# Expert blocks of 32 rows in four lanes, every expert loaded once and copied to its other lanes

## The edit

Blocks have 32 rows, and a turn has four lanes of one block each. An expert with more than 32 rows gets two, three or four lanes of the same turn (with more than 128, two turns). Experts with several lanes are placed from the second turn on, and the first turn takes the first four experts that need one lane. Only the lowest lane of an expert is loaded; in each phase ScalarE copies into lane 1 and VectorE into lanes 2 and 3, always, from the lane that `own` names (it can be the lane itself). `wbuf` is now a ring of three phases of four 1 MB pieces, so that phase `ph` and phase `ph + 3` share a place. The rows of the first turn are gathered by a small product of their own; the product that sorts all rows (`gather(0)`, `gather(1)`) moves into the first turn, between its phases. The guess is experts 0 to 3 for the four lanes of the first turn. The table has seven columns per block and is made with blocks on partitions, then spread by a product with ones.

```diff
-SLOTS = 64
+SLOTS = 32
 NSUB = P // SLOTS
-MAXB = NE + (2 * T - NE) // SLOTS
-MAXP = -(-MAXB // NSUB)
-MINP = 2 * T // SLOTS // NSUB
+PHASES, RING = 6, 3
+MAXP = 16
+MINP = 2 * T // P
 TAB = 2
-NB = 2 * MAXP + NSUB
+NB = NSUB * (MAXP + 1)
+COLS = 7
 NPOS = 2 * T
...
+        def piece(l, i, ph, at):
+            if isinstance(i, int) and i == 0 and RING <= ph < RING + ASIDE[l]:
+                return aside[ph - RING][:, bass.ds(at, PIECE)]
+            return wbuf[:, bass.ds(at + ph % RING * NSUB * PIECE, PIECE)]
+        def loaded(eng, l, i, ph):
+            if isinstance(i, int) and i == 0 and RING <= ph < RING + ASIDE[l]:
+                eng.wait_ge(moe[l].aside[ph - RING], 2 * 16 * NSUB)
+            else:
+                more = 2 if ph < RING else 0 if ph < RING + ASIDE[l] else 1
+                eng.wait_ge(moe[l].landed[ph], (i + more) * (16 * NSUB))
...
                 sp.wait_ge(route_ready, l + 1)
+                def entries(col, turn, most):
+                    return [sp.value_load(tab[0:1, bass.ds(turn * NSUB + (j + TAB + col * NB), 1)], min_val=0, max_val=most)
+                            for j in range(NSUB)]
+                def load(ph, dst, ids, flags, landed):
+                    for j in range(NSUB):
+                        sp.dma_start(dst(j), experts_src(l)[ph // 2][bass.ds(ids[j] * P, P), (ph % 2) * PIECE:(ph % 2 + 1) * PIECE],
+                                     cond=(flags[j] > 0)).then_inc(landed, 16)
+                def into(ph, turn):
+                    ids, flags = turn
+                    load(ph, lambda j: ring(ph, j), ids, flags, m.landed[ph])
+                ids, wrong = entries(0, 0, NE - 1), entries(6, 0, 1)
+                for ph in range(RING):
+                    sp.wait_ge(m.landed[ph], 16 * NSUB)
+                    into(ph, (ids, wrong))
+                for n in range(ASIDE[l]):
+                    sp.wait_ge(m.aside[n], 16 * NSUB)
+                    load(RING + n, lambda j: aside[n][:, j * PIECE:(j + 1) * PIECE], ids, wrong, m.aside[n])
+                flags = entries(5, 0, 1)
+                for ph in range(RING + ASIDE[l], PHASES):
+                    sp.wait_ge(m.used[ph - RING], 1)
+                    into(ph, (ids, flags))
                 passes = sp.value_load(tab[0:1, 0:1], min_val=MINP, max_val=MAXP)
...
+                now = entries(0, 1, NE - 1), entries(5, 1, 1)
+                for ph in range(PHASES):
+                    if ph < RING:
+                        sp.wait_ge(m.used[ph if ph < ASIDE[l] else ph + RING], 1)
+                    else:
+                        sp.wait_ge(m.used[ph - RING], 2)
+                    into(ph, now)
+                with sp.Fori(2, passes) as turn:
+                    now = entries(0, turn, NE - 1), entries(5, turn, 1)
+                    for ph in range(PHASES):
+                        if ph < RING:
+                            sp.wait_ge(m.used[ph + RING], turn)
+                        else:
+                            sp.wait_ge(m.used[ph - RING], turn + 1)
+                        into(ph, now)
+                return sp.snap(passes)
...
                 def turn(i):
...
+                    own = act.value_load(tab[0:1, bass.ds(i * NSUB + (1 + TAB + 4 * NB), 1)], min_val=0, max_val=PIECE)
+                    def repeat(ph):
+                        loaded(act, l, i, ph)
+                        act.nop(nofuse=True)
+                        a.activation(piece(l, i, ph, PIECE), piece(l, i, ph, own), ACT.Copy).then_inc(m.lane1, 1)
+                    for ph in range(4):
+                        repeat(ph)
+                    act.wait_ge(m.used[1], i + 1)
                     act.wait_ge(m.hid, i + 1)
                     a.activation(sigb, ps[:, 4, :], ACT.Sigmoid).then_inc(m.sig, 1)
+                    if isinstance(i, int) and i == 0:
+                        for b in range(4):
+                            act.wait_ge(m.gath, b + 2)
+                            sorted_tokens(0, b)
                     if isinstance(i, int) and i == 1 and part is not None:
                         ada_back(part)
+                    repeat(4)
...
+                wide4 = [P, 4, NE]
+                incl, excl, widths = (spread4[:, i, :, :] for i in range(3))
+                link(v.tensor_tensor(over5[:, :, :], count.rearrange("p (o e) -> p o e", o=1).to_broadcast([P, 5, NE]),
+                                     thr[:, :].rearrange("p (c o) -> p c o", o=1).to_broadcast([P, 5, NE]), ALU.is_gt))
+                link(v.tensor_tensor(classes[:, :, :], over5[:, 1:5, :], over5[:, 0:4, :], ALU.subtract))
+                link(v.tensor_tensor(widths, classes[:, :, :],
+                                     width[:, :].rearrange("p (c o) -> p c o", o=1).to_broadcast(wide4), ALU.mult))
+                link(v.scalar_tensor_tensor(out=spread4[:, 2, 0, :], in0=over5[:, 0, :], scalar=2.0 * NSUB,
+                                            in1=spread4[:, 2, 0, :], op0=ALU.mult, op1=ALU.add))
+                link(v.tensor_tensor_scan(spread4[:, 0, :, :].rearrange("p c e -> p (c e)"), ones[:, :],
+                                          spread4[:, 2, :, :].rearrange("p c e -> p (c e)"), 0.0, ALU.mult, ALU.add))
+                link(v.tensor_tensor(excl, incl, widths, ALU.subtract))
...
+                link(v.tensor_reduce(place, classes[:, :, :].rearrange("p c e -> p e c"), AX.X, ALU.add))
...
+                chosen(gslot, place, float(SLOTS))
+                picks(route_ins, pick0, iota[:, 0:P], gslot, m.pick)
...
+                eid, there, begin, left, own, loads, wrong = (byblk[0:NB, i:i + 1] for i in range(COLS))
+                link(v.scalar_tensor_tensor(out=begin, in0=there, scalar=b32, in1=begin, op0=ALU.mult, op1=ALU.add))
+                link(v.scalar_tensor_tensor(out=left, in0=there, scalar=nb32, in1=left, op0=ALU.mult, op1=ALU.add))
+                link(v.tensor_scalar(own, own, turn0, 0.0, ALU.subtract, ALU.max))
+                link(v.scalar_tensor_tensor(out=loads, in0=own, scalar=lane, in1=there, op0=ALU.is_equal, op1=ALU.mult))
+                link(v.scalar_tensor_tensor(out=wrong, in0=eid, scalar=b, in1=loads, op0=ALU.not_equal, op1=ALU.mult))
...
                 def turn(i):
                     lk = Link(dve, m.link, i * EXPERT_LINKS + n0)
+                    own = [dve.value_load(tab[0:1, bass.ds(i * NSUB + (j + TAB + 4 * NB), 1)], min_val=0, max_val=j * PIECE)
+                           for j in (2, 3)]
+                    def repeat(ph):
+                        loaded(dve, l, i, ph)
+                        dve.nop(nofuse=True)
+                        v.tensor_copy(piece(l, i, ph, 2 * PIECE), piece(l, i, ph, own[0])).then_inc(m.lane23, 1)
+                        dve.wait_ge(m.lane23, (i * PHASES + ph) * 2 + 1)
+                        dve.nop(nofuse=True)
+                        v.tensor_copy(piece(l, i, ph, 3 * PIECE), piece(l, i, ph, own[1])).then_inc(m.lane23, 1)
+                    for ph in range(4):
+                        repeat(ph)
                     dve.wait_ge(m.sig, i + 1)
                     lk(v.tensor_tensor(hid, ps[:, 4, :], sigb, ALU.mult))
-                    dve.wait_ge(m.used[3], i + 2)
+                    dve.wait_ge(m.used[3], i + 1)
                     v.tensor_tensor(hid, hid, ps[:, 5, :], ALU.mult).then_inc(m.hid, 1)
...
-                    expert_tokens(i + 1)
+                    repeat(4)
+                    repeat(5)
                     if isinstance(i, int):
                         if part is not None:
                             ada_rows(part)
...
+                        dve.wait_ge(m.tables_mm, 2)
+                        link(v.tensor_copy(slotof[:, :, :], ps[:, 5, 0:2 * MAXP].rearrange("p (i n) -> p i n", i=2)))
                         link(v.tensor_scalar(slotof[:, 0, :], slotof[:, 0, :], 1.0, None, ALU.subtract))
...
+                pe.wait_ge(cols_ready, (7, 14)[l])
+                for k in range(DC):
+                    if k == DC // 2:
+                        pe.wait_ge(m.tables, 1)
+                        mm(ps[:, 3, 0:COLS * NB], ones[0:NB, :], expand[0:NB, :, :], start=True, stop=True, **kw).then_inc(m.tables_mm, 1)
+                    for a in range(TT):
+                        if k == 0:
+                            pe.wait_ge(m.pick, a + 1)
+                        last = mm(ps[:, 6 + k // 4, (k % 4) * P:(k % 4 + 1) * P], htok[:, a, k:D:DC],
+                                  pick0[:, a, :], start=(a == 0), stop=(a == TT - 1), **kw)
+                last.then_inc(m.gath, 1)
...
                 def turn(i):
-                    pe.wait_ge(m.xg, (i + 1) * NSUB)
+                    if isinstance(i, int) and i == 0:
+                        pe.wait_ge(m.xg, 2)
+                    else:
+                        pe.wait_ge(m.xg, i * NSUB + 2)
                     for ph in range(4):
                         bank, h = 4 + ph // 2, ph % 2
...
+                        pe.wait_ge(m.lane1, i * PHASES + ph + 1)
```

(97 more changed lines are left out.)

204 lines of the change are left out of this document (110 added, 94 removed).

## What the kernel has to compute

```python
glog = (ht @ wg + bg).astype(jnp.float32)
g_sel = jnp.argmax(glog, axis=-1).astype(jnp.int32)
elog = jnp.take_along_axis(elog_all, g_sel[:, None, None], axis=1)[:, 0]
top_v, top_i = lax.top_k(elog, TOP_K)                 # TOP_K = 2
gate_w = jax.nn.softmax(top_v, axis=-1) * p_g[:, None]
eid = (g_sel[:, None] * EXPERTS_PER_GROUP + top_i).reshape(-1)
...
def run_block(args):
    idx, e = args
    xb = ht_pad[idx]                                   # rows of one expert
    hid = jax.nn.silu(xb @ w_gate[e]) * (xb @ w_up[e]) # 1024 -> 512, twice
    return hid @ w_down[e]                             # 512 -> 1024
```

## The kernel as it stood

| | before |
|---|---|
| median of 3 runs | 1381.61 us (1381.52 to 1382.08) |
| profiled execution, its own time | 1383.36 us |
| its span | 1381.6 us |
| granted TensorE clock, mean | 0.966 |
| TensorE busy (PE) | 1241.6 us, 90% |
| VectorE (DVE) / ScalarE (ACT) / GpSimd (POOL) busy | 429.1 / 216.2 / 127.9 us |
| moved by DMA | 491.80 MB, mean 356 GB/s |
| chain of waits that ended last | PE 42%, DMA 40%, DVE 10% |

### Profiler output for the unedited kernel

How to read it: one execution, slowest core, us unless ns; L and a number is a source line. 1 busy time by engine, 2 the same in 40 slices (tenths; PEclk the granted TensorE clock), 3 DMA queues, 4 the chain that set the end, 5 groups by cost and what they waited for, 6 DMA issues and landing times.

```text
span 1381.6 us, 16484 instructions
## 1 busy us (share of the span) xinstructions
PE 1241.6 (90%) x5852; PEld 755.3 (55%) x5852; DVE 429.1 (31%) x771; ACT 216.2 (16%) x386; POOL 127.9 (9%) x163
## 2 busy tenths in 40 slices
PE   6983998999998999988999979899999889999897
PEld 3872777455444444444457868755554444444445
DVE  2599736511111111111114596641111111111112
ACT  2352333100000000000003261320000000000001
POOL 5184200000000000000000640002000000000000
PEclk9996988999999999999999989899999999999998
DMA  9949356699999999999999956637999999999980
GB/s 356 323 166 388 151 207 282 272 397 421 423 422 421 422 421 422 422 422 421 422 415 399 409 225 262 274 159 326 423 422 421 422 422 422 422 422 421 422 338 31
DMA packets 90396, 491.80 MB, mean 356 GB/s; under 512 B 11224, under 2 KB 22008, under 8 KB 41208
## 3 DMA queue, kind: packets, MB, share of 16 engines
q1 hardware_dynamic: 89768, 491.10, 87.3%
q10 hardware_dynamic: 592, 0.23, 0.1%
HBM read 540.59 MB, written 1.05 MB: 392 GB/s over the span
## 4 chain that ended last, share of the span: by engine, by line
PE 42%; DMA 40%; DVE 10%; ACT 2%; issue 2%; POOL 2%; SPq 1%; ACTq 0%; DVEq 0%; POOLq 0%
DMA wbuf<-in_moe_w_up 38%; PE ps L1435 18%; PE ps L1475 6%; DVE trio L870 5%; PE ps L1404 3%; PE ps L1291 3%; PE ps L1298 2%; PE ps L1460 2%; DMA wbuf<-in_ada_w 1%; PE ps L1330 1%; PE ps L1256 1%; PE ps L1241 1%; PE ps L1367 1%; DVE trio L1158 1%; PE ps L1360 1%
## 5 line engine op out<-in xcount | busy, mean ns | idle before, releaser
L1435 PE MATMUL ps<-wbuf,rowsum 128*64 128x512 f32 x2016 | 456.7, 600 | 61.3 <-DMA wbuf<-in_moe_w_up 50.1
L1435 PEld LDWEIGHTS ps<-wbuf,rowsum 128*64 128x64 f32 x2016 | 213.8, 198 | 299.7 <-issue 293.6
L1475 PE MATMUL ps<-wbuf,V 128*64 128x512 f32 x1056 | 233.9, 595 | 1.4 <-ACT V L678 1.4
L1475 PEld LDWEIGHTS ps<-wbuf,V 128*64 128x64 f32 x1056 | 72.8, 137 | 144.0 <-issue 142.3
L1404 PE MATMUL ps<-sg,V 128*128 128x256 f32 x528 | 127.8, 386 | 2.7 <-DVE V L1122 2.7
L1404 PEld LDWEIGHTS ps<-sg,V 128*128 128x128 f32 x528 | 95.7, 191 | 37.3 <-issue 22.6
L1120 DVE TENSOR_SCALAR sg<-iota,slotof 128x256 f32<-128x256 f32 x33 | 13.7, 414 | 306.1 <-PE ps L1475 306.1
L1109 DVE TENSOR_TENSOR V<-V,ps 128x512 f32<-128x512 f32 x33 | 22.7, 687 | 242.3 <-PE ps L1435 242.3
L1107 DVE TENSOR_TENSOR V<-ps,trio 128x512 f32<-128x512 f32 x33 | 22.8, 692 | 216.4 <-ACT trio L674 216.4
L870 DVE SCALAR_TENSOR_TENSOR trio<-V,par,trio 128x256 f32<-128x256 f32 x150 | 86.6, 634 | 1.1
L678 ACT ACTIVATE V<-ps 128x512 f32<-128x512 f32 x33 | 19.7, 597 | 379.6 <-PE ps L1460 379.6
(11 more groups left out here) (261 smaller groups left out, 1036.7 us busy)
## 6 DMA issues: line engine op xcount, KB each, us to landing
wbuf<-in_moe_w_down SPq DMA_DIRECT2D x140, 1024.0 KB
wbuf<-in_moe_w_up SPq DMA_DIRECT2D x136, 1024.0 KB
wbuf<-in_moe_w_gate SPq DMA_DIRECT2D x132, 1024.0 KB
adabuf<-in_ada_w SPq DMA_DIRECT2D x18, 2048.0 KB
wbuf<-in_ada_w SPq DMA_DIRECT2D x3, 4096.0 KB, 17.9
wbuf<-in_cm_w SPq DMA_DIRECT2D x8, 1024.0 KB
wab<-in_moe_w_gate SPq DMA_DIRECT2D x8, 1024.0 KB
adabuf<-in_fin_ada_w SPq DMA_DIRECT2D x4, 2048.0 KB
```

What stands on the lines that cost most here:

```text
L1435: last = mm(ps[SLOTS * j:SLOTS * (j + 1), bank, :], xg[:, SLOTS * j:SLOTS * (j + 1), 4 * h + k], w[j][:, k * F:(k + 1) * F], start=(h == 0 ...
L1475: last = mm(ps[SLOTS * j:SLOTS * (j + 1), 6 + n, :], hidT[:, 2 * h + k, SLOTS * j:SLOTS * (j + 1)], wbuf[:, o:o + 512], start=(h == 0 and ...
```

## Measured

The kernel now needs 0.94% more time.

| | before | after |
|---|---|---|
| median | 1381.84 us (4 runs) | 1395.68 us (1394.66 to 1399.38, 4 runs) |
| ratio to before | | 1.0094, 95% interval 1.0077 to 1.011 |
| moved by the main queue | 491.10 MB | 472.23 MB |
| TensorE busy | 1241.6 us, 90% | 1005.8 us, 72% |
| granted TensorE clock, mean | 0.966 | 0.846 |

The kernel became 13.8 us slower by the medians (1.0% by them, 0.94% by the ratio), although it moves 18.87 MB less: 18 pieces of 1,048,576 bytes, three experts. At the 422 GB/s that the queue keeps when it is full, they are 44.7 us. So 58.5 us came in elsewhere.

The account below looks back on a forecast made before the run. Weight transfers were taken to bound the expert stages. From 1381.6 us, -30 for removed second loads and +28 for restarts, missed guesses and turns with few experts gave 1379.6, less some 3 at the end: 1377 us, range 1353 to 1400.

Parts of the forecast that it names:

- +25 us for all that comes in: Added time: queue restarts +16, missed guesses +6, turns with few distinct experts +6, less some 3 for a sooner end.
- What bounds the stage: Expert stages: weight transfers bound them, at 422 GB/s and a share of 1.01; a turn of two experts takes 29.8 us.
- How many loads go: Expert weights: one to three second loads of an expert are removed; for two, -30 us.
- Four lanes cost TensorE what two cost: Expert turns: 0.114 us a matmul against 0.227, so four lanes cost TensorE about a present turn of two.
- Copies beside the path: Lane copies: about 1.4 us per piece, 17 us a turn, off the path except at the start.
- some 3 us: End of the last turn: it ends sooner behind its transfers, which gives some 3 us back.
- The term of +6 us for turns with few distinct experts: Turns with few distinct experts: TensorE and copies bind there, +6 us.
- The estimate of +8 us per layer: First turns: the queue restarts only after copies and two or three phases, +8 us per layer, +16 in all.
- Wrong guesses, +6 us: First turns: guesses no longer hold because experts of over 32 tokens leave that turn, about +6 us.
- The strongest way to the other side: Whole kernel: only one second load exists (-15 us) and the guesses miss, giving 1395 us; slower had chance 0.40 overall.

## Review

### Why the prediction's sum held in its range and its direction did not

The prediction was 1377 us with a range of 1353 to 1400, faster by 0.3%. Measured were 1395.68 us: inside the range, 1% slower, and the wrong way. It had taken -30 us for the loads that go and +25 us for all that comes in; measured are -44.7 and +58.5 us. The main cause is the copies: they cost 68 us, and the prediction had set them beside the path.

**What bounds the stage.** That the transfers of weights bound the expert stages was right for the old pace and for every new turn that loads four experts (59.6 us for 25.2 MB at 422 GB/s). It does not hold for the short turns below.

**How many loads go.** Mis-sized, to the good side: one to three second loads were expected to go, -30 us for two. The queue moved 18.87 MB less, three experts, 44.7 us.

**Four lanes cost TensorE what two cost.** Right at the full clock. A phase of 32 instructions on four lanes takes 3.65 us, 0.114 us each, as the 160 matmuls on 32 columns had shown in the profile before. But TensorE now stands idle in long stretches, and its clock falls there. Windows of 6 us around the first work of turn 2, behind a wait of 10.7 us that ends at 297.3 us (PE busy, clock, DMA share, GB/s):

```profile
294.00:300.00 6.00, 2.69 (x16) 0.50 0.10 44
300.00:306.00 6.00, 6.00 (x48) 0.76 0.20 45
306.00:312.00 6.00, 4.59 (x44) 1.00 1.00 418
312.00:318.00 6.00, 3.94 (x20) 0.60 1.01 429
```

The granted clock is 0.50, which is 1.2 GHz, in the first stretch of work behind the idle one, and 1.00 only from 306 us on. A phase then takes 5.7 to 6.6 us and not 3.65. The Trainium skill, "TensorE: Matmul & The Clock Gate", section "HAM oscillation — how this bites in real kernels", describes the same pattern: bursts of matmuls shorter than the wait for the next weights start at the low clock each time. The trace agrees, with these windows. With eight unused matmuls added ahead of two phases of a turn the clock stood at 1.00 in six of the seven short turns, and the kernel took 1384.38 us, 12 us less than the changed kernel by the ratio. The prediction had no term for this.

**Copies beside the path.** This is the step that failed. Copies of about 17 us a turn were said to lie beside the path except at the start, and got no term in the turns. Their length was over-estimated, if anything: a copy of 128x2048 took VectorE 1.227 us, 12 of them 14.7 us a turn. The Trainium skill, "VectorE: DVE Perf Modes", section "Mode 2×_2P — use both read ports for one tensor", says that a float32 copy within SBUF may use both read ports and so run at twice the rate; the trace agrees, with 1227 ns for 2048 elements here, 0.60 ns each, against 683 ns for 512 that are read from PSUM, 1.33 ns each. What was wrong was to set VectorE's busy sum against the turn's transfers. A copy stands between every landed phase and its matmuls. Where transfers are the limit and buffers hold the slack, that delay vanishes, and so it did in the four-load turns (59.6 us on average with the copies, 58.8 to 61.6 us without). In the short turns it lies on a cycle: copies, phase 0, transfer of phase 3 into the place that phase 0 frees, copies, phase 3, down phases, copies. VectorE takes up the next turn's copies only behind the down product of this one, so they can't run ahead. With the copies left out (so that experts with over 32 rows get wrong values, with the same bytes and matmuls), the kernel took 1327.56 us, 68 us less than the changed kernel and 55 us less than the kernel before. That is the main cause of the outcome: the copies cost 68 us, more than the 44.7 us that the loads they make unnecessary had cost. Of the 68 us, 51.6 lie in the seven short turns and 13.5 in the first turn of layer one. They hold what the waits for copies do to the clock, too: without the copies it stood at 1.00 in all short turns. The rest of the change, without them, is worth some 10 us beyond those loads. In the changed kernel layer two's last turn ends 9.4 us behind the last landing (1362.8 to 1372.2), where it was 20 us before (1340 to 1360.0); the prediction had given this some 3 us.

**The short turns.** The term of +6 us for turns with few distinct experts, where TensorE and copies bind, named the right turns and was far too small. Seven short turns (about two experts each by rate and length) took 36.7 to 41.4 us for 29.8 us of transfers, 61 us over (sum of the periods less 7 x 29.8). Three things lengthen them, and they overlap. The copies: without them the same turns take 29.4 to 33.1 us. The ring of three phases: with a fourth 4 MB buffer for phase 3 in layer one these turns fell to 33.3 to 34.9 us and layer one ended 16.5 us sooner. And the clock: 35.1 to 38.4 us with it kept up by added matmuls. Each edit shortens the same cycle, and the clock moves with each (0.87 to 0.95 in the four turns with the fourth buffer, 0.81 to 0.95 without it), so their gains can't be added.

**The first turn.** The estimate of +8 us per layer until the queue starts again was about right from the moment that the routing's table is read. From the first load that depends on it to the restart it took 10.1 and 10.6 us before (242.3 to 252.4, 907.5 to 918.1), and 18.4 and 21.7 us after (234.7 to 253.1, 908.4 to 930.0). In layer one the table was ready 7.6 us sooner, which hid this; in layer two the queue restarted 12 us later. Without the copies the same stretches are 11.4 and 15.2 us (236.4 to 247.8, 870.9 to 886.0). A second delay in layer one had no term: VectorE did 9.9 us of row operations ahead of the second turn's rows and copies, and the queue stood at 0.60 in that turn. Moving them in between two copies gave 5 us (1391.12 us).

**Wrong guesses, +6 us.** None. In both layers the queue stood still between the loads that a wrong guess would have repeated and the restart:

```profile
235.00:253.00 18.00, 9.89 (x69) 3.25 (x73) 12.42 (x21) 8.78 (x6) 0.00 (x0) 0.63 0.00 1
911.00:930.00 19.00, 12.33 (x104) 4.43 (x108) 12.24 (x18) 8.25 (x6) 0.00 (x0) 0.74 0.01 2
```

The last two numbers are DMA share and GB/s.

**The strongest way to the other side** was given as 1395 us, the time that was measured, but for other reasons: one load saved and guesses missed. Three were saved and no guess missed, so that it came out at this time is luck. So is that the range held it: two errors, 15 us too little saved and 34 us too little added, went against each other.

What stays open: how much of the lost time is the clock's in each single case. With the row operations moved, and with the fourth buffer in layer one, turns 2 to 4 of layer two, which neither edit touches, took 3 and 8 us more in sum than in the changed kernel, mostly with the clock at 0.83 instead of 0.91 to 0.95; why it fell in one and not in the other was not followed.

### What to carry to other kernels

A step put between a transfer's landing and its use is free only where enough buffered work stands behind it; ask this of the turns with the least to load, not of the average one, and walk round the cycle "use frees the buffer, load, prepare, use" once in time. The engine's busy sum against the turn's length doesn't show it. When work is packed so that an engine now waits in long stretches, count its matmuls behind each wait at the lower clock.

### What the runs showed of the hardware

- Float32 matmuls on four column groups of 32 took half of what those on two groups of 64 take: 0.114 us each for 512 columns an instruction, 3.65 us for a phase of 32 at the full clock, against 0.227 us.
- Added matmuls can make a kernel faster: 126.5 us of them, put for the most part into TensorE's idle time, took 12 us off.
- The clock differs between kernels in stretches of the same code. With layer one 16.5 us shorter, the unchanged stage behind it took 6.1 us more and showed 0.82 and not 0.86 in the same 40 us of its work; with the added matmuls, which it doesn't hold, it took 4.3 us more. Single effects under some 8 us can hide behind that.
- A transfer that its condition skips still counts in the profile's "HBM read", going by the counts: it rose from 540.59 to 603.50 MB while the queue moved 18.87 MB less: 62.91 MB are 60 pieces, as many as the issued transfers of expert weights rose by (432 to 492).
